# A decoder layer on one core: last norm and prompt attention restructured, operand tiles and one-hot tables spaced anew

## The chip, the cores and the metric
One NeuronCore of a Trainium2 chip runs the whole program. The metric is the device time of one execution in microseconds; lower is better. A core has five engines that run side by side and meet at semaphores: TensorE (PE, matrix products into PSUM), VectorE (DVE), ScalarE (ACT), GpSimd (POOL) and SyncE (SP, which here only issues DMAs).

## The reference
256 prompt tokens and 32 sample tokens (8 sequences of 4) pass one layer of width 2048; the 288 tokens are handled together. In outline:

```
z = x @ w_in + b_in                       # q (16 heads of 64), k and v (4), u, two gates
attn = sliding-window attention with sinks # window 128; prompt in two blocks of 128 queries
pool = windows of 2, 4, 8, 16 over u
tok = (sigmoid(g_pool) * pool @ w_pool + sigmoid(g_attn) * attn @ w_attn_br) @ w_out
h = layer_norm(ALPHA * x + tok) * g1 + b1
# PEER: per token and head the top 16 of 128 x 128 experts, gate = softmax of their scores
q = h @ w_query;  s = q . sub_keys;  idx, gate = top 16 of sums of top 16
peer = sum over chosen experts of gelu(h . peer_u[idx]) * gate * peer_v[idx]
y = layer_norm(ALPHA * h + peer) * g2 + b2
```

In prompt attention a query at position p sees the keys p-127 to p. For a block of 128 queries and the two key blocks (previous and own), query i sees offsets j > i of the previous block and j <= i of its own. The first query block has no previous keys. Everything is float32 at the interface.

## The kernel before
**Layout.** Activations lie transposed: feature on the partition, token along the row, so an activation of width 2048 is 16 tiles of 128 x 288. Each weight matrix comes as units of 128 output features with 16 tiles of 128 x 128. To keep float32 accuracy with the faster float32r products, each operand is split in a rounded part (hi) and the rest (lo), and a product is w_hi*x_hi + w_hi*x_lo + w_lo*x_hi: for a unit of 16 tiles 48 matmuls of 288 columns, in two halves of 24 (`product`, lines 1412, 1413, 1418). The PEER part is dense: gelu(h . u) for all 16384 experts, times a gate matrix that is zero where an expert isn't chosen, times peer_v.

**Order.** The units follow one another in one stream: u, kv, q, gates, pool, attn, out, query, peer_u (128 units), peer_v (128 units). SP loads raw weights into two slots in halves, ACT rounds them to w_hi (`hi`, line 734), POOL subtracts to w_lo (line 707), TensorE multiplies, ACT or DVE takes the result out of PSUM. Each engine has one written order; semaphores count what is done.

**Operand buffers.** a_hi and a_lo hold x, then the merged branches, then h; their tiles are T + 4 = 292 columns apart. b_hi and b_lo hold the pooled rows, the attention output, g1 times the residual for the query projection, and in peer_v the gated activations of two blocks; their tiles are TW = T + 8 = 296 apart. The query products read T + 2 = 290 columns, as two more columns hold g1 and b1.

**Prompt attention** runs between the products of the gates (`with pe.Fori(0, QG) as m` from line 1540 on): for each of 4 head groups six gate units, j = 0 to 5. Ahead of unit 0 TensorE computes scores of both query blocks (line 1551) into SB4. DVE masks and scales them and forms softmax separately for block 0 (128 keys) and block 1 (256 keys) (lines 1130 to 1137, `softmax`, `divide`), ACT takes the exponentials ahead of unit 1. Ahead of units 3, 4 and 5 TensorE turns one block of probabilities each (line 1562) in bank TB, ACT copies each out (line 859), and `values` multiplies with v ahead of unit 5 and after it. Before the first head group DVE copies the queries (`join_halves`, line 1085), after it has subtracted the sample's attention output.

**First norm.** The query products start on g1 * residual before the mean is known: `first_queries` takes tiles 0 to 13 of two units, `norm_sums` the sums between them, and then tiles 14 and 15. ACT's `hi("query", 0, 1)` for the third unit waits for the outs_done of the first.

**Gates' one-hots.** For each group of 4 tokens DVE writes tables of one-hot rows (`onehots`, 128 columns apart) and TensorE multiplies them, 4 matmuls of 256 columns ahead of each unit of 9 blocks of peer_u (line 1700).

**Last norm.** While the last peer_v units run, DVE adds each to R, and keeps sums of R and its squares (`norm_first`, n = 1); tile 15 comes last. Then `last_sums` on TensorE (lines 584 to 607): the mean of all tokens on every partition in LNP[0] from SUMF and tile 15, column sums in STAT with 96 partitions x 3, from which DVE computes 1/deviation (`norm_last`, lines 529 to 541), and RSTD, broadcast by a matmul with a diagonal. Centring (R - mean) is done by DVE for tiles 0 to 3 and by POOL for pairs of tiles 4 to 15 (line 562, from a copy MEAN that ACT makes); DVE scales all 16 by RSTD (line 551); the affine R * g2 + b2 is ACT's for tiles 0 to 12 (line 964) and DVE's for 13 to 15 (line 521). SP stores pairs of tiles in order (line 697).

Of the kernel before, what the change touches and what calls it, by code (L numbers as in the profile page):

```python
# [19 lines left out]
F32R = mybir.dt.float32r  # L20
# [5 lines left out]
P = 128  # L26
# [47 lines left out]
POOL_PAIRS = range(2, 8)  # L74
AFFINE = 13
# [23 lines left out]
TW = T + 8  # L99
# [4 lines left out]
for _name, _n in (("ident", 128), ("cos", T), ("sin", T), ("mask", 2 * WIN), ("smask", WIN + 4 * NS),  # L104
                  ("ratio", PG * 16), ("iota", 128)):
    CONST[_name] = (_c, _c + _n)
    _c += _n
# [11 lines left out]
def const_table():  # L119
# [24 lines left out]
    put("iota", np.arange(128)[None, :])  # L144
    return t
# [22 lines left out]
def layer(nc, xT, w_in, w_pool, w_attn, w_out, w_query, keysT, peer_u, peer_v, vecs, consts,  # L168
# [3 lines left out]
    with ctx:  # L172
# [36 lines left out]
        F = sb("F", [P, (212863 - 4 * (6 * KT * P + KT * T + 2 * KT * (T + 4) + 2 * KT * TW + VECS + CONSTS + P)) // 4 - 32])  # L209

# [46 lines left out]
        SP_, o = carve(o, 4, 2 * WIN)  # L257
# [26 lines left out]
        I1T, o_ab = carve(max(o, o_ab + 6 * TOKS * P), T)  # L284
# [15 lines left out]
        RP, RP1 = ps[0:TOK3, 4, 3:6], ps[0:TOK3, 4, 6:9]  # L300
        ONE, DIAG = GG[0:TOK3, 29, 0:P], GG[0:TOK3, 30, :].rearrange("p (c t) -> p c t", c=3)
# [6 lines left out]
        def V(name):  # L308
# [9 lines left out]
        w0_hi, w0_lo = sem("first_w_hi"), sem("first_w_lo")  # L318
        vec_in = sem("vec_in")
# [13 lines left out]
        h_pt, h_ptc, h_pv, h_oh, h_ol = (sem(n) for n in (  # L333
            "h_probs_turned", "h_probs_copied", "h_pv", "h_o_hi", "h_o_lo"))
        ln_pe, ln_dve, n_aff, n_hi, n_lo = (sem(n) for n in (
            "ln_pe", "ln_dve", "ln_scaled", "h_hi", "h_lo"))
        n_full, y_affine = sem("h_ready"), sem("y_affine_by_dve")
        ln_mean, ln_pcentred = sem("ln_mean"), sem("ln_centred_by_pool")
# [71 lines left out]
        def norm_first(ve, own, link, n, take, scale):  # L410
# [72 lines left out]
            low(KT - 1)  # L483

# [28 lines left out]
        def norm_last(ve, link):  # L513

            by_pool = [2 * p + j for p in POOL_PAIRS for j in range(2)]
            own_tiles = [e for e in range(KT) if e not in by_pool]

# [6 lines left out]
            def centre(e):  # L524
                ve.tensor_tensor(R[:, e, :], R[:, e, :], LNP[0], ALU.subtract).then_inc(ln_centred, 1)

# [4 lines left out]
            ve.wait_ge(ln_mean, 2)  # L531
            centre(own_tiles[0])
# [9 lines left out]
            for e in own_tiles[1:]:  # L542
                centre(e)

            ve.wait_ge(ln_pe, 3 + 4)
            for e in range(KT):
                if e in by_pool:
                    ve.wait_ge(ln_pcentred, by_pool.index(e) // 2 + 1)
                else:
                    ve.wait_ge(ln_centred, own_tiles.index(e) + 1)  # L550
                ve.tensor_tensor(R[:, e, :], R[:, e, :], RSTD, ALU.mult).then_inc(n_aff, 1)
                if e - 2 >= AFFINE:
                    affine(e - 2)
            for e in range(KT - 2, KT):
                affine(e)

        def norm_pool(pool):

            pool.wait_ge(ln_mean, 2)
            for p in POOL_PAIRS:  # L560
                r = R[:, 2 * p:2 * p + 2, :]
                pool.tensor_tensor(r, r, bc(MEAN, 1, 2), ALU.subtract).then_inc(ln_pcentred, 1)
# [22 lines left out]
        def last_sums(pe):  # L585
# [8 lines left out]
            sums = SUMF, SQF  # L594
            last = R[:, KT - 1, :], SQ[:, (KT - 1) % 2]
            pe.wait_ge(ln_dve, 3 + 3)
            pe.matmul(LNP[0], ones[:, :], SUMF, start=True, stop=False)
            for k in range(2):
                columns(k, sums[k], True)
            tile_shifted(pe, 1, KT - 1)  # L600
            pe.matmul(LNP[0], ones[:, :], last[0], start=False, stop=True)
            columns(0, last[0], False).then_inc(ln_pe, 1)
            pe.wait_ge(squared, 2 * KT)
            columns(1, last[1], False).then_inc(ln_pe, 1)

            pe.wait_ge(ln_dve, 3 + 4)
            pe.matmul(RSTD, ONE, DIAG.rearrange("p c t -> p (c t)"), start=True, stop=True).then_inc(ln_pe, 1)

# [13 lines left out]
        def _(sp):  # L622
# [69 lines left out]
            for e in range(0, KT, 2):  # L692
                if e < AFFINE:
# [1112 lines left out]
```

## Time and profile before

| | before |
|---|---|
| median of 3 runs | 2324.58 us (2323.92 to 2325.8) |
| profiled execution | 2323.83 us |
| its span | 2322.1 us |
| mean granted TensorE clock | 0.998 |
| busy: PE, DVE, ACT, POOL | 99%, 61%, 38%, 73% |

The span runs from the first to the last instruction; the execution's own time has 1.7 us more around it. Busy times are of one profiled execution. PE rows are matmuls, whose durations overlap (they are pipelined), so the distance from one row's start to the next is what an instruction costs, not its duration. A row with xN merges N like instructions.

### The profile page before, as it was taken

Reading aid. Unit: us, or ns where it says so; the run is one execution under the profiler, and the core shown is the slowest. Engines: PE = TensorE matmul, PEld = TensorE weight load, DVE = VectorE, ACT = ScalarE, POOL = GpSimd, SP = SyncE. Lnnn points to the kernel's source line nnn. Section 1 sums busy time; section 2 is a strip of 40 time slices with the busy share of each in tenths; the row PEclk is TensorE's granted clock in tenths of the full one; section 3 lists DMA queues with packets and bytes.
Section 4 is the critical chain, followed back from the end, with each engine's and each line's share of the span. In section 5 each row is a group of like instructions: output and inputs, shape, how many; then the busy total and the mean of one; then the engine's idle time right before and its main releaser. Section 6 shows DMA issues by size and latency. Waiting matters only on the chain.

```text
span 2322.1 us, 48204 instructions
## 1 busy us (share of the span) xinstructions
PE 2305.7 (99%) x17575; PEld 2297.9 (99%) x17575; DVE 1415.2 (61%) x2373; ACT 882.8 (38%) x1109; POOL 1699.5 (73%) x702
## 2 busy tenths in 40 slices
PE   9999999999999999999999999999999999999997
PEld 9999999999999999999999999999999999999997
DVE  3984554355569954656556540756666777666655
ACT  5444453345534443333333333333333333333334
POOL 4876677776677777767676767777777777777775
PEclk9999999999999999999999999999999999999999
DMA  7554445654445555666666668766666666666543
GB/s 255 168 199 146 145 145 204 220 170 151 150 163 191 191 188 184 218 214 208 217 207 214 210 217 260 273 210 204 207 215 220 217 207 209 206 204 215 199 164 114
DMA packets 141275, 458.25 MB, mean 197 GB/s; under 512 B 14448, under 2 KB 37232, under 8 KB 140656
## 3 DMA queue, kind: packets, MB, share of 16 engines
q1 hardware_dynamic: 116944, 416.42, 55.0%
q10 hardware_dynamic: 24264, 40.93, 4.8%
q8 instruction: 44, 0.72, 0.1%
q14 instruction: 23, 0.19, 0.0%
HBM read 416.40 MB, written 43.28 MB: 198 GB/s over the span
## 4 chain that ended last, share of the span: by engine, by line
PE 95%; DVE 4%; ACT 1%; issue 0%; DMA 0%; ACTq 0%; DVEq 0%
PE ps L1412 30%; PE ps L1413 30%; PE ps L1418 30%; PE ps L1700 1%; DVE F L1010 1%; PE ps L1453 1%; DVE F L1011 1%; PE ps L1626 1%; PE ps L1645 0%; DVE b_lo L1024 0%; PE ps L1460 0%; DVE R L1039 0%; PE ps L615 0%; ACT R L964 0%; PE ps L1551 0%; DVE b_hi L1023 0%
## 5 line engine op out<-in xcount | busy, mean ns | idle before, releaser
L707 POOL TENSOR_TENSOR w_lo<-raw,w_hi 128x1024 fp32r<-128x1024 f32 x692 | 1691.1, 2465 | 606.9 <-ACT w_hi L734 576.0
L734 ACT ACTIVATE w_hi<-raw 128x1024 fp32r<-128x1024 f32 x690 | 692.5, 1052 | 690.9 <-PE ps L1418 661.6
L1412 PE MATMUL ps<-a_hi,w_hi 128*128 128x288 f32 x3072 | 824.8, 295 | 0.0
L1413 PE MATMUL ps<-a_lo,w_hi 128*128 128x288 f32 x3072 | 822.6, 294 | 0.0
L1412 PE MATMUL ps<-b_hi,w_hi 128*128 128x288 f32 (+1 forms) x2432 | 656.7, 296 | 0.4 <-ACT w_hi L734 0.4
L1413 PE MATMUL ps<-b_lo,w_hi 128*128 128x288 f32 (+1 forms) x2432 | 655.5, 295 | 0.0
L1412 PEld LDWEIGHTS ps<-a_hi,w_hi 128*128 128x128 f32 x3072 | 577.7, 188 | 2.4 <-issue 2.2
L1413 PEld LDWEIGHTS ps<-a_lo,w_hi 128*128 128x128 f32 x3072 | 577.9, 188 | 0.1
L1418 PE MATMUL ps<-a_hi,w_lo 128*128 128x288 f32 x3072 | 467.3, 294 | 0.0
L1413 PEld LDWEIGHTS ps<-b_lo,w_hi 128*128 128x128 f32 x2432 | 457.9, 188 | 0.1
L1412 PEld LDWEIGHTS ps<-b_hi,w_hi 128*128 128x128 f32 x2432 | 456.9, 188 | 0.9 <-issue 0.8
L1418 PEld LDWEIGHTS ps<-a_hi,w_lo 128*128 128x128 f32 x3072 | 424.8, 188 | 0.0
L1418 PE MATMUL ps<-b_hi,w_lo 128*128 128x288 f32 (+1 forms) x2432 | 373.1, 295 | 0.0
L1418 PEld LDWEIGHTS ps<-b_hi,w_lo 128*128 128x128 f32 x2432 | 340.0, 188 | 0.2 <-POOL w_lo L707 0.2
L1358 DVE TENSOR_TENSOR R<-R,ps 128x288 f32<-128x288 f32 x240 | 103.1, 448 | 250.7 <-PE ps L1418 250.7
L906 ACT ACTIVATE F<-ps 128x288 f32<-128x288 f32 x128 | 52.5, 410 | 505.8 <-PE ps L1418 505.7
L1353 DVE TENSOR_TENSOR b_lo<-F,b_hi 128x288 fp32r<-128x288 f32 x128 | 170.9, 1335 | 4.4
L1323 DVE COPY F<-ps 128x512 f32<-128x512 f32 x72 | 49.8, 691 | 199.0 <-PE ps L1700 199.0
L1351 DVE TENSOR_TENSOR F<-F 128x288 f32<-128x288 f32 x128 | 120.7, 943 | 75.7 <-DMA F<-gate_scratch 68.8
L1352 DVE CAST b_hi<-F 128x288 fp32r<-128x288 f32 x128 | 154.7, 1208 | 4.4
L1331 DVE TENSOR_TENSOR g_stage<-ps,F 128x512 f32 (+1 forms) x72 | 81.2, 1127 | 0.1
L801 ACT ACTIVATE F<-ps,vec 128x288 f32 (+1 forms) x32 | 16.0, 501 | 110.6 <-PE ps L1418 110.6
(238 smaller groups left out, 1255.6 us busy)
## 6 DMA issues: line engine op xcount, KB each, us to landing
raw<-in_peer_u SPq DMA_DIRECT2D x256, 512.0 KB, 4.1
raw<-in_peer_v SPq DMA_DIRECT2D x256, 512.0 KB, 3.9
raw<-in_w_in SPq DMA_DIRECT2D x96, 512.0 KB, 3.9
gelu_scratch<-F ACTq DMA_DIRECT2D x32, 576.0 KB, 5.7
gate_scratch<-g_stage ACTq DMA_DIRECT2D x36, 512.0 KB, 5.8
F<-gelu_scratch SPq DMA_DIRECT2D x32, 576.0 KB, 5.8
raw<-in_w_out SPq DMA_DIRECT2D x32, 512.0 KB, 3.7
raw<-in_w_query SPq DMA_DIRECT2D x32, 512.0 KB, 3.7
```

The source lines that it names most:

```text
L707: pool.tensor_tensor(wl[:, j, s], raw[:, j, s], wh[:, j, s].bitcast(F32), ALU.subtract).then_inc(lo_ready, 1)
L734: act.activation(wh[:, k, s], raw[:, k, s], ACT.Copy).then_inc(hi_ready, 1)
L906: act.activation(ST[:, j // 4, j % 4, :], ps[:, j % 2, 0:T], ACT.Gelu).then_inc(ev_act, 1)
L1323: copied = own.inc(ve.tensor_copy(GS, both[:, :, 1, :]))
L1331: ve.tensor_tensor(to[:, :, :, TOKS * j:TOKS * j + TOKS].rearrange("p a e t -> p t (a e)"), both[:, :, 0, :], GS, ALU.add).then_inc(g_ev, 1)
L1351: link(ve.tensor_tensor(a, a, g, ALU.mult))
L1352: link(ve.tensor_copy(bh[:, 8 * s + e, 0:T], AB[:, s, e, :]))
L1353: ve.tensor_tensor(bl[:, 8 * s + e, 0:T], AB[:, s, e, :], bh[:, 8 * s + e, 0:T].bitcast(F32), ALU.subtract).then_inc(act_ready, 1)
L1358: ve.tensor_tensor(R[:, j, :], R[:, j, :], ps[:, ROT[(o + 2) % 4], 0:T], ALU.add).then_inc(ev_dve, 1)
L1412: pe.matmul(out, w, mh(k), start=(n == 0), stop=False)
L1413: pe.matmul(out, w, ml(k), start=False, stop=False)
L1418: last = pe.matmul(out, wl[:, slot, t * P:t * P + P], mh(k), start=False, stop=(n == len(tiles) - 1))
```

## The change
Pitches: b_hi and b_lo tiles 292 apart, one-hot tables 132 apart. The constants get a column `row` with the partition's number.

```diff
-TW = T + 8
+TW = T + 4
-              nc.sbuf_tensor("onehots", [P, 2, 3, TOKS, P], F32R) as OH):
-            pass
+              nc.sbuf_tensor("onehots", [P, 2, 3, TOKS, P + 4], F32R) as onehots):
+            OH = onehots[:, :, :, :, 0:P]
```

Prompt attention: the scores of the later query block against the previous and its own key block, each masked to a large negative number where invalid, are merged by a maximum into one block of 128 (PB[:, 1]); block 0 is PB[:, 0]. One softmax handles both. TensorE turns two blocks. DVE splits the second, after it is turned, into the part for the previous key block and that for the own one. The copy of the first head group's queries moves ahead of the sample's subtractions.

```diff
 # DVE, per head group m
+                in_window, upto = (bc(C("mask")[:, n * WIN:n * WIN + WIN], 1, 4) for n in range(2))
+                ve.wait_ge(h_scores, 2 * m + 3)
+                blocks = SB4[:, :, 0:3 * WIN].rearrange("p g (k n) -> p k g n", k=3)
+                for c in range(2):
+                    link(ve.scalar_tensor_tensor(out=PB[:, c], in0=blocks[:, 2 * c], scalar=SCALE, in1=upto, ...))
+                link(ve.scalar_tensor_tensor(out=blocks[:, 1], in0=blocks[:, 1], scalar=SCALE, in1=in_window, ...))
+                link(ve.tensor_tensor(PB[:, 1], PB[:, 1], blocks[:, 1], ALU.max))
+                link(ve.tensor_reduce(sx[0], PB, AX_X, ALU.max))
...
+                ve.tensor_tensor(PB, PB, bc(sx[3], 3, WIN), ALU.mult).then_inc(h_prob, 1)
+                ve.wait_ge(h_pt, 2 * m + 2)
+                link(ve.scalar_tensor_tensor(out=PS[:, 0], in0=bc(C("iota"), 1, 4), scalar=C("row"), in1=turned,
+                                             op0=ALU.is_lt, op1=ALU.mult))
+                ve.tensor_tensor(PS[:, 1], turned, PS[:, 0], ALU.subtract).then_inc(h_masked, 1)
 # ACT
-                    if j in (3, 4, 5):
-                        n = j - 3
-                        act.wait_ge(h_pt, 3 * m + n + 1)
-                        dst = (CS, PS[:, 0], PS[:, 1])[n]
-                        act.activation(dst, TB..., ACT.Copy).then_inc(h_ptc, 1)
+                        act.activation(PB, PB, ACT.Exp).then_inc(h_exp, 1)
+                        act.activation(SX[:, 1, :], SX[:, 1, :], ACT.Exp).then_inc(h_exp, 1)
+                    if j == 3:
+                        act.wait_ge(h_pt, 2 * m + 1)
+                        act.activation(CS, TB..., ACT.Copy).then_inc(h_ptc, 1)
 # TensorE
-                    if j in (3, 4, 5):
+                    if j in (3, 4):
+                        c = j - 3
+                        if c == 0:
+                            pe.wait_ge(h_prob, m + 2)
+                            pe.wait_ge(h_masked, m + 1)
+                        else:
+                            pe.wait_ge(h_ptc, m + 1)
                         for g in range(KVH):
-                            last = pe.transpose(TB[:, g * P:g * P + P], src[:, g, kb * P:kb * P + P], ident)
+                            last = pe.transpose(TB[:, g * P:g * P + P], PB[:, c, g], ident)
```

First norm: `hi` takes half_free; for the third query unit the first weight half waits for `q0_half`, which the last of the first `first_queries(0, early)` sets, and the second half for outs_done as before.

Last norm: the sum of all tiles is completed by DVE in SUMA. TensorE takes the column sums of SUMF, SQF and the last tile first, then the mean. Tiles 5, 8, 11, 12, 14 and 15 are centred by TensorE into PSUM (identity times R, plus -1/2048 times SUMA), tiles 0 to 2 by DVE, the others by POOL. RSTD is broadcast a second time into LNP[0], and ACT copies it to RS0 for the tiles centred in PSUM. The affines are shared anew, and the stores of tiles 0, 1, 14 and 15 are single, that of 14 by ACT.

```diff
+CENTRE_POOL = (range(3, 5), range(6, 8), range(9, 11), range(13, 14))
+CENTRE_PE = (5, 8, 11, 12, 14, 15)
+CENTRE_DVE = (0, 1, 2)
+BY_ACT, BY_POOL, BY_DVE = (0, *range(2, 8), 9, 11, 13), (1, 8, 10, 12, 14), (15,)
 # norm_first, end
+            if n == 1:
+                ve.wait_ge(ln_dve, 3 + 3)
+                tile_shifted(ve, 1, KT - 1)
+                ve.tensor_tensor(SUMA, SUMF, R[:, KT - 1, :], ALU.add).then_inc(sum_full, 1)
 # last_sums, TensorE
+            def centre(n):
+                pe.matmul(CEN[n], ident, R[:, CENTRE_PE[n], :], start=True, stop=False)
+                pe.matmul(CEN[n], NEG, SUMA, start=False, stop=True).then_inc(ln_tcentred, 1)
             pe.wait_ge(ln_dve, 3 + 3)
-            pe.matmul(LNP[0], ones[:, :], SUMF, start=True, stop=False)
+            columns(0, SUMF, True)
+            columns(1, SQF, True)
             tile_shifted(pe, 1, KT - 1)
-            pe.matmul(LNP[0], ones[:, :], last[0], start=False, stop=True)
+            columns(0, R[:, KT - 1, :], False).then_inc(ln_pe, 1)
             pe.wait_ge(squared, 2 * KT)
+            columns(1, SQ[:, (KT - 1) % 2], False).then_inc(ln_pe, 1)
+            pe.wait_ge(sum_full, 1)
+            pe.matmul(LNP[0], ones[:, :], SUMA, start=True, stop=True).then_inc(ln_pe, 1)
+            centre(0)
             pe.wait_ge(ln_dve, 3 + 4)
             pe.matmul(RSTD, ONE, DIAG..., start=True, stop=True).then_inc(ln_pe, 1)
+            pe.wait_ge(ln_centred, len(CENTRE_DVE))
+            pe.matmul(LNP[0], ONE, DIAG..., start=True, stop=True).then_inc(ln_pe, 1)
+            for n in range(1, len(CENTRE_PE)):
+                centre(n)
 # norm_last, DVE: scaling of a tile centred in PSUM
+                    ve.wait_ge(ln_tcentred, CENTRE_PE.index(e) + 1)
+                    ve.wait_ge(rstd_copied, 1)
+                    ve.tensor_tensor(R[:, e, :], CEN[CENTRE_PE.index(e)], RS0, ALU.mult).then_inc(n_aff, 1)
 # norm_pool: after the second pair affine(1), after the last centring affines 8, 10, 12, 14
+                pool.tensor_scalar(R[:, e, :], R[:, e, :], V("g2")[:, e:e + 1], V("b2")[:, e:e + 1],
+                                   ALU.mult, ALU.add).then_inc(y_pool, 1)
```

## Rows read from the trace of the kernel before
**Rows 1.** The page: busy time, share, instructions; and the chain's shares by engine.
```profile
PE 2305.7 (99%) x17575; PEld 2297.9 (99%) x17575; DVE 1415.2 (61%) x2373; ACT 882.8 (38%) x1109; POOL 1699.5 (73%) x702
...
PE 95%; DVE 4%; ACT 1%; issue 0%; DMA 0%; ACTq 0%; DVEq 0%
```
**Rows 2.** Timeline of PE, peer_u: start us, us, engine, line, op, out<-in, count.
```profile
1391.37 1.22 PE L1418 MATMUL ps<-a_hi,w_lo 128*128 128x288 f32 x8
...
1489.44 1.21 PE L1418 MATMUL ps<-a_hi,w_lo 128*128 128x288 f32 x8
```
**Rows 3.** Timeline of PE, attention projection (first two) and peer_v (last two).
```profile
378.64 1.22 PE L1418 MATMUL ps<-b_hi,w_lo 128*128 128x288 f32 x8
...
426.35 1.22 PE L1418 MATMUL ps<-b_hi,w_lo 128*128 128x288 f32 x8
...
1492.60 1.22 PE L1418 MATMUL ps<-b_hi,w_lo 128*128 128x288 f32 x8
...
2303.96 1.22 PE L1418 MATMUL ps<-b_hi,w_lo 128*128 128x288 f32 x8
```
**Rows 4.** Timeline of PE, the two halves of one query unit.
```profile
554.27 1.24 PE L1418 MATMUL ps<-b_hi,w_lo 128*128 128x290 f32 x8
...
557.51 1.25 PE L1418 MATMUL ps<-b_hi,w_lo 128*128 128x290 f32 x8
```
**Rows 5.** Timeline of PE, one group of gate matmuls in peer_u.
```profile
906.94 0.63 PE L1700 MATMUL ps<-onehots 128*128 128x256 f32 x4
907.41 0.29 PE L1412 MATMUL ps<-a_hi,w_hi 128*128 128x288 f32 x1
```
**Rows 6.** Timeline of PE, one group of transposes, second head group.
```profile
255.50 0.60 PE L1562 MATMUL ps<-cst,F 128*128 128x128 f32 x4
255.85 0.38 PE L1412 MATMUL ps<-a_hi,w_hi 128*128 128x288 f32 x1
```
**Rows 7.** Timeline of DVE, softmax of the second head group.
```profile
236.51 0.69 DVE L1130 SCALAR_TENSOR_TENSOR F<-ps,cst 128x512 f32<-128x512 f32 x1 [0.46 <-PE ps L1551]
...
239.19 2.32 DVE L1055 TENSOR_TENSOR F<-vec,F 128x4 f32<-128x4 f32 x1
...
245.95 2.50 DVE L1085 COPY F<-R 32x288 f32 x8
...
256.14 3.18 DVE L1064 TENSOR_TENSOR F<-F 128x1024 f32<-128x1024 f32 x1
```
**Rows 8.** Waits of PE: line and what ended them, us, times, longest.
```profile
PE ps L1551 <- DVE F L1085: 0.9, 1, 0.9
PE ps L1412 <- ACT w_hi L734: 0.4, 1, 0.4
```
**Rows 9.** Timelines of PE, DVE, ACT and POOL at the end.
```profile
2305.01 0.65 PE L597 MATMUL ps<-F,ones 128*128 128x288 f32 x2
2305.50 1.10 PE L590 MATMUL ps<-ones,F 128*96 128x1 f32 x12
2306.46 0.73 PE L601 MATMUL ps<-R,ones 128*128 128x288 f32 x2
...
2310.26 0.75 PE L607 MATMUL ps<-F 96*128 96x288 f32 x2 [2.13 <-DVE F L541]
...
2308.54 0.15 DVE L534 SCALAR_TENSOR_TENSOR F<-ps,F 96x3 f32<-96x3 f32 x1
...
2309.76 0.45 DVE L541 TENSOR_TENSOR F<-cst,ps 96x288 f32<-96x288 f32 x1
...
2311.22 5.99 DVE L551 TENSOR_TENSOR R<-R,ps 128x288 f32<-128x288 f32 x16
...
2311.70 6.85 ACT L964 ACTIVATE R<-R,vec 128x288 f32<-128x288 f32 x13 [2.77 <-DVE R L551]
...
2308.15 8.21 POOL L562 TENSOR_TENSOR R<-R,F 128x576 f32<-128x576 f32 x6 [9.76 <-ACT F L959]
```
**Rows 10.** Table by stretch at the end: busy of each engine, granted clock, DMA.
```profile
2311.00:2312.00 1.00, 0.02 (x1) 0.00 (x0) 1.00 (x4) 0.30 (x1) 1.00 (x1) 0.50 0.00 0
```

More of the change, by code:

```diff
@@ L144, in const_table @@
     put("iota", np.arange(128)[None, :])
+    put("row", np.arange(P)[:, None])
     return t
@@ L300, in layer @@
         RP, RP1 = ps[0:TOK3, 4, 3:6], ps[0:TOK3, 4, 6:9]
+        SUMA, NEG = GG[:, 21, :], GG[:, 31, 0:P]
+        CEN = [ps[:, b, 0:T] for b in (0, 1, 2, 5, 3, 4)]
         ONE, DIAG = GG[0:TOK3, 29, 0:P], GG[0:TOK3, 30, :].rearrange("p (c t) -> p c t", c=3)
@@ L895, in _ @@
             for l in range(1, NHALF):
-                hi("query", l - l % 2, l % 2)
+                hi("query", l - l % 2, l % 2, half_free=q0_half if l == 1 else None)
                 ev_query(l - 1)
@@ L1114, in _ @@
                 .then_inc(s_prob, 1)
+            join_halves(QS, lambda r, half: R[r, half:half + 1, :]).then_inc(h_q, 1)
             ve.wait_ge(s_oh, 2)
@@ L1118, in _ @@
                     .then_inc(s_ol, 1)
[L1121 removed]
             with ve.Fori(0, QG) as m:
[L1123 to L1137 removed]
+                own.start(m, 10)
@@ new lines, in _ @@
+                link(ve.scalar_tensor_tensor(out=blocks[:, 1], in0=blocks[:, 1], scalar=SCALE, in1=in_window,
+                                             op0=ALU.mult, op1=ALU.add))
+                link(ve.tensor_tensor(PB[:, 1], PB[:, 1], blocks[:, 1], ALU.max))
+                sx = [SX[:, n, :].rearrange("p (c g) -> p c g", c=2) for n in range(4)]
+                link(ve.tensor_reduce(sx[0], PB, AX_X, ALU.max))
+                link(ve.tensor_tensor(sx[0], sx[0], sink, ALU.max))
+                ve.tensor_tensor(sx[1], sink, sx[0], ALU.subtract).then_inc(h_sm, 1)
@@ new lines, in _ @@
+                ve.tensor_tensor(PB, PB, bc(sx[0], 3, WIN), ALU.subtract).then_inc(h_sm, 1)
+                join_halves(QS, lambda r, half: R[r, bass.ds(2 * m + 2 + half, 1), :]).then_inc(h_q, 1)
+                ve.wait_ge(h_exp, 2 * m + 2)
+                link(ve.tensor_reduce(sx[2], PB, AX_X, ALU.add))
+                link(ve.tensor_tensor(sx[2], sx[2], sx[1], ALU.add))
+                link(ve.reciprocal(sx[3], sx[2]))
+                ve.tensor_tensor(PB, PB, bc(sx[3], 3, WIN), ALU.mult).then_inc(h_prob, 1)
@@ L1652, in _ @@
                 pe.wait_ge(ev_dve, DVE_EV0["out"] + KT - 1 + j)
-                first_queries(j, early)
+                last = first_queries(j, early)
                 if j == 0:
+                    last.then_inc(q0_half, 1)
                     norm_sums(pe)
```

147 lines of the change are left out of this document (70 added, 77 removed).

## The prediction
> **What bounds the kernel now.** I read the page's busy shares and its chain of waits first. TensorE is busy for 99% of the span and makes up 95% of the chain [rows 1], so away from the end of the program a change counts only as far as it moves TensorE: fewer columns, less time per instruction, or a gap closed. DVE (61%) and POOL (73%) have room.
>
> I then read TensorE's timeline for the pace of the weight products. A half product is 24 matmuls of 288 columns; the eight w_lo matmuls that end one print as one row, so two such rows and the number of half products between them give the pace. With operands from a_hi and a_lo (292 columns apart) in the two last peer_u blocks, 31 half products lie between the rows: 1489.44 - 1391.37 = 98.07 us, 3.1635 each [rows 2]. With b_hi and b_lo (296 apart), the attention projection has 15 in 47.71 us, 3.181 each; peer_v has 255 in 811.36 us, from which I take 0.5 for the two fp32 matmuls of the last norm's first mean (L597's pair in the rows of the tail), leaving 3.180 [rows 3]. So b costs 16.4 ns more per half product, 0.7 ns per matmul. Both stretches with b show it, with quite different work beside them, and both take weights from the same slots as a's products do. What they share is the b buffer: I read the difference as belonging to it.
>
> The query products stream 290 columns of b: 557.51 - 554.27 = 3.24 us per half product [rows 4]. Two columns more on 24 matmuls should add 48 x 0.458 = 22 ns at a's pace per column; the row shows about 59 over 3.181. Some 37 ns come from how this operand lies or ends. Address matters there, and it can go the bad way too.
>
> **b tiles 292 columns apart.** a already lies so. If the pitch makes the difference, b's 308 half products (256 peer_v, 16 attention, 32 query, about 4 pooling) lose 16.4 ns each: 308 x 0.0164 = 5.05 us, all on the path. Bounds: nothing, and against us, 37 ns more each (the query's excess), 11.4 us. I take 5.05, the nearest measured buffer. It isn't certain, since the extra constant column also moves b's start, and pitch and start can't be separated here.
>
> The Trainium skill speaks against this saving: SBUF — State Buffer, section "SBUF: two separate sides", says that only the port pair shared by DVE and GpSimd contends and that TensorE waits on nobody. By that rule pitch would change nothing; it is rival 1. The 16.4 ns between rows of one instruction shape is what speaks against it.
>
> **One-hot tables 132 apart.** Four gate matmuls of 256 columns take 907.41 - 906.94 = 0.47 us, 0.1175 each [rows 5]. At a's pace 256 columns should take 0.1172. Nothing is left to gain, so I take 0; bounds are a's and b's difference, 0.7 ns either way on 288 matmuls, 0.2 us.
>
> **Prompt attention.** The two key blocks of the later query block are merged (each key offset is valid in just one), so TensorE turns two groups of probabilities per head group instead of three. A group of four transposes delays the next product by 0.35 us and makes its first matmul about 0.1 longer [rows 6]: 0.45 us, times 4 head groups, 1.8 us. Bounds 0.35 and 0.55 per group, 1.4 to 2.2 us.
>
> DVE's work becomes one chain, and the first turn now waits for all of it. At 1024 or 512 elements a row it is: four operations of 0.69 = 2.8; reduce 1.2; two small ones up to 1.1 and 2.3; subtract 1.2; eight copies 2.5; after the exponential, reduce 1.2, add 1.5, reciprocal 0.2, multiply 3.2; with 0.5 of links 17.7 us. From 236.51 [rows 7] it ends at 254.2; TensorE turns at 255.50. The cover is 1.3 us per head group; without it TensorE would wait with its whole queue behind. ACT's exponentials come at the same point of its order and take one table load as before; it has one 1024-element pass instead of a 512 and a 1024, and one copy instead of three. The new mask operations on DVE (2 x 0.7) follow the second turn and are wanted only after the sixth product, two products or 12.7 us later. Free.
>
> The stall ahead of the first head's scores, 0.9 us for the query copies (L1085) [rows 8], goes: these now stand ahead of DVE's wait for the sample output, where DVE only waits for ACT. Next late would be DVE's two subtractions there, which today are finished before the copies. 0.9 us.
>
> **First norm, early conversion.** ACT converts the first weight half of the third query unit as soon as those tiles are used, behind its norm_act, with one more first_queries call and the late ones still ahead on TensorE (42 + 12 matmuls, 7 us). TensorE's 0.4 us wait for it [rows 8] goes, and the w_lo half comes 1 us sooner, which also takes some 0.15 of lateness away. 0.55 us; bounds 0.3 and 0.7. The second half's conversion ends 1 us after the release and is wanted 3 us after it.
>
> **The last norm.** Times are on the clock of before. Now: two mean matmuls over SUMF (0.49) and two over the last tile (0.5) stand in front of the column sums; DVE starts on the variance at 2308.54, gets the diagonal going at 2309.76, TensorE broadcasts from 2310.26, the 16 scalings start at 2311.22 at 0.37 each, and ACT's 13 affines, from 2311.70, are what ends last, at 2318.55 [rows 9]. From there to the span's end are 3.55 us: two queued stores, then the landing.
> After: the four mean matmuls are behind both sums, so the variance starts at about 2307.0 and the scalings at 2309.7, 1.5 us sooner. SUMA adds 0.45 on DVE at 2305.75, hidden beside the column sums. The full mean costs TensorE 0.48 and is read by ACT near 2307.6, so POOL still starts near 2308.1. POOL (six pairs in 8.21 us, so 0.70 a tile) finishes tiles 3, 4 at 2309.5, 6, 7 at 2310.9, affine 1 at 2311.6, 9, 10 at 2313.0, 13 at 2313.7: each at or ahead of its scaling. TensorE centres six tiles with four passes of 0.24 us each: the first right after the mean, the other five from 2310.4, the last ready at 2315.3; DVE wants tile 15 at 2315.2. DVE ends near 2316.0 with its own affine. ACT's ten affines and one copy end at 2316.1. POOL's affines of 8, 10, 12, 14 end at 2316.5: this is last. Its store is alone on ACT's queue, so 3.2 us instead of 3.55: end 2319.8 against 2322.1, 2.2 us with rounding down. What is not in the trace is POOL's affine with two per-partition operands: at half of 0.70 DVE and ACT set the end, a gain of 2.8; at 1.40 each the last is ready at 2320.0, a loss of 1.1. I take the middle, as a one-input pass over half a pair's columns.
> The 13 stores' bytes are unchanged; they now start some 1.5 us sooner.
>
> **Sum.** 5.05 + 0 + 1.8 + 0.9 + 0.55 + 2.2 = 10.5 us. The profiled execution took 2323.83 (its span 2322.1 and 1.7 around it); the median of the runs is 0.75 above. 2323.83 - 10.5 = 2313.3, and on the scale of the medians 2314.1.
>
> **Rivals.** 1. *Pitch does nothing.* b keeps 3.180 us and 5.05 of the gain goes: 2319.2. For it: a's and b's phases also differ in how tiles are paired with weights. Against: pairing differs between peer_v and the query too and neither reaches a's pace. 25%.
> 2. *Slower: b's reads get worse.* Tiles now start off even places and some may behave as the 290-column reads do, 37 ns more per half product: 308 x 0.037 = 11.4 against the 5.45 of everything else, 2323.83 - 5.45 + 11.4 = 2329.8, on the medians' scale 2330.5. It decides from 18 ns per half product on. a at this very pitch speaks against it. 5%.
> 3. *The tail's clock.* TensorE's granted clock is 0.50, the 1.2 GHz level, from 2311 on, after it had stood idle for 2.1 us [rows 10]. If it falls there still, the centring passes double to 1.9 us a tile: tile 15 is ready near 2319.4, scaled and made affine by 2320.2, the end 2323.4, a loss of 1.3 instead of 2.2 gained: 2317.6. Against: TensorE now has the broadcast and centring where it idled. 8%.
> The Trainium skill, TensorE: Matmul & The Clock Gate, section "Part 1: The HAM clock gate", has the rate follow how busy the engine has recently been, which leans to the full rate here.
> 4. *The one DVE chain is late* by 2 us or more in each head group and the transposes' gain turns into a wait of 8 us in all: about 2321. 4%.
>
> **The numbers.** The forecast, 2314.1, has 58%, its own range 2311.5 to 2316.5. 0.2% is 4.65 us, so faster means below 2319.9. Faster: nearly all of the forecast (0.57), half of rival 1, whose 2319.2 lies beside the limit (0.125), rival 3 (0.07): 0.77. Slower: rival 2, 0.05. Within: 0.18. The range 2310.5 to 2320.5 takes the forecast, rival 3 and most of rival 1, and leaves out rivals 2 and 4 with the edges.
>
> **What would show it.** Step one: the w_lo rows of peer_v 3.16 us apart instead of 3.18. Attention: two L1562-like groups a head group, no wait ahead of them, no 0.9 us wait before the scores. Norm: no 0.4 us gap at the third query unit. Tail: scalings begin 1.5 us nearer to the last product, a centring pass takes 0.24 us with the clock at 1.00, and the stretch from the last w_lo row to the span's end shrinks from 18.1 to about 15.9 us. The prediction is wrong if the b rows stay at 3.18, or if POOL's affine passes take over a microsecond.

## The result and the profile after

The changed kernel takes 2319.68 us (median; 2319.39 to 2320.21), the kernel before in the same comparison 2324.19: ratio 0.9981, interval 0.9974 to 0.9987. That is 4.5 us or 0.19% less, where 10.5 us less were forecast. The sign was right; the size was less than half. The time lies beside rival 1's 2319.2, but, as the experiments show, not by rival 1's mechanism.

To find where the missing 6 us are, I take each phase from the start of its first product matmul to the start of the next phase's, in the two profiled executions:

```
us                 before   after   change   forecast
to the first loop   31.38   31.67   +0.29      0
u, kv, q           101.81  101.82    0         0
gates + attention  230.50  227.86   -2.64     -2.7
pool, attn          63.72   64.05   +0.33     -0.3
out, first queries 117.23  116.61   -0.62     -0.4 to -0.5
query              100.21   99.05   -1.16     -0.6
peer_u (gates' tables) 845.64 847.53 +1.89     0
peer_v             814.53  814.43   -0.10     -4.2
from there to the end 17.04 15.08   -1.96     -2.2
```

Two rows are far off: peer_v and peer_u. All the rest is within 0.7 us. The changes add up to 4.0 us, the difference of these two executions; the medians differ by 4.5, and where the other 0.5 is likely to lie is said at the end of this section. The timeline of TensorE, peer_v's first two blocks, changed kernel (start us, duration, engine, line, operation; answers to [rows 3]):

```profile
1490.69 1.22 PE L1478 MATMUL ps<-b_hi,w_lo 128*128 128x288 f32 x8
...
1538.09 1.22 PE L1478 MATMUL ps<-b_hi,w_lo 128*128 128x288 f32 x8
1541.26 1.22 PE L1478 MATMUL ps<-b_hi,w_lo 128*128 128x288 f32 x8
...
1589.25 1.23 PE L1478 MATMUL ps<-b_hi,w_lo 128*128 128x288 f32 x8
```

Between the first two rows are 15 half products, and between the last two as well. The first block reads b's tiles 0 to 7: 47.40 / 15 = 3.160 us each, as good as a's 3.1635 in [rows 2], and even a little better. The second block reads tiles 8 to 15: 47.99 / 15 = 3.199, 19 ns worse than before. The 14 blocks behind them alternate in the same way. What one half of the buffer gains, the other gives back; the mean, 3.180, is the old one. The attention projection reads tiles 8 to 15 only, and it became slower throughout, 48.00 / 15 = 3.200 against 3.181:

```profile
376.33 1.23 PE L1478 MATMUL ps<-b_hi,w_lo 128*128 128x288 f32 x8
...
424.33 1.23 PE L1478 MATMUL ps<-b_hi,w_lo 128*128 128x288 f32 x8
```

The units with gate matmuls, changed kernel:

```profile
903.15 0.64 PE L1760 MATMUL ps<-onehots 128*128 128x256 f32 x4
...
909.97 0.64 PE L1760 MATMUL ps<-onehots 128*128 128x256 f32 x4
```

They are 6.82 us apart. Before, the group that follows the one in [rows 5] was 6.79 after it. There are 72 such units; at 27 ns more each they make the 1.9 us of peer_u.

The prompt attention did what it should. DVE's chain of the second head group (first and last two of it):

```profile
235.44 1.42 DVE L1173 SCALAR_TENSOR_TENSOR F<-ps,cst 128x512 f32<-128x512 f32 x2 [0.46 <-PE ps L1611]
...
246.36 2.18 DVE L1187 TENSOR_TENSOR F<-F 128x8 f32<-128x8 f32 x1
...
248.81 3.14 DVE L1189 TENSOR_TENSOR F<-F 128x1024 f32<-128x1024 f32 x1
```

It takes 251.95 - 235.44 = 16.5 us, where 17.7 were summed from [rows 7], and TensorE's first turn stands at 254.43, 2.5 us later. Nothing waits. TensorE's waits in the changed kernel have neither of the two lines of [rows 8]:

```profile
PE ps L1505 <- DVE ones L1022: 1.5, 1, 1.5
PE ps L634 <- DVE R L550: 0.3, 1, 0.3
PE ps L1562 <- DVE F L1119: 0.3, 1, 0.3
PE ps L632 <- DVE F L547: 0.3, 1, 0.3
```

The end, against [rows 9]: timelines of PE, DVE, ACT and POOL, changed kernel.

```profile
2301.95 1.23 PE L1478 MATMUL ps<-b_hi,w_lo 128*128 128x288 f32 x8
2303.02 1.10 PE L611 MATMUL ps<-ones,F 128*96 128x1 f32 x12
...
2306.98 0.75 PE L632 MATMUL ps<-F 96*128 96x288 f32 x2 [0.28 <-DVE F L547]
2308.07 0.75 PE L634 MATMUL ps<-F 96*128 96x288 f32 x2 [0.34 <-DVE R L550]
2308.66 0.65 PE L617 MATMUL ps<-R,cst 128*128 128x288 f32 x2
...
2313.03 0.65 PE L618 MATMUL ps<-F 128*128 128x288 f32 x2
...
2307.94 1.90 DVE L564 TENSOR_TENSOR R<-R,ps 128x288 f32<-128x288 f32 x5
...
2313.72 0.46 DVE L558 TENSOR_TENSOR R<-ps,F 128x288 f32<-128x288 f32 x1 [0.22 <-PE ps L618]
2314.21 0.43 DVE L532 TENSOR_SCALAR R<-R,vec 128x288 f32<-128x288 f32 x1
...
2309.24 4.76 ACT L1000 ACTIVATE R<-R,vec 128x288 f32<-128x288 f32 x9
...
2311.81 2.37 POOL L574 TENSOR_SCALAR R<-R,vec 128x288 f32<-128x288 f32 x4
```

From the last w_lo row to the first scaling pass 7.26 us before and 5.99 now. POOL's affine, which no row of before had, takes 2.37 / 4 = 0.59 us. POOL is done at 2314.18 and ACT at 2314.00; DVE's last scaling waits 0.22 us for TensorE's sixth centred tile and ends last, at 2314.64 with its affine. From that row (2301.95) to the span's end are 16.15 us against 18.14: 2.0 us less, for 2.2 forecast.

The profiled execution of before had a short end. In two other traces of kernels with before's last norm (pitch_alone and shift_alone, below) the granted clock falls to 0.50 while TensorE still waits for DVE, and the broadcast takes 1.33 us instead of the 0.75 in [rows 9]. pitch_alone:

```profile
2305.76 1.33 PE L607 MATMUL ps<-F 96*128 96x288 f32 x2 [2.13 <-DVE F L541]
```

From the first matmul of the last norm to the end these take 17.46 and 17.45 us, where this execution of before takes 17.04 and the changed kernel 15.08. Against them the new last norm is worth 2.4 us. That probably makes up most of the 0.5 between traces and medians, but the medians' executions have no trace that shows it.

### The profile page after: what moved, and what is told of

Read it like the earlier page. It is cut to its first block, busy times and chain, and to the rows that moved or that the text cites. A ratio compares the mean times of both kernels' runs of the same rounds, so it can differ in the third digit from the quotient of the medians.

```text
span 2318.1 us, 48161 instructions
## 1 busy us (share of the span) xinstructions
PE 2311.2 (100%) x17583; PEld 2302.0 (99%) x17583; DVE 1394.8 (60%) x2356; ACT 875.3 (38%) x1091; POOL 1698.2 (73%) x705
## 4 chain that ended last, share of the span: by engine, by line
PE 95%; DVE 4%; issue 0%; ACT 0%; ACTq 0%; DVEq 0%
PE ps L1472 30%; PE ps L1478 30%; PE ps L1473 30%; PE ps L1760 1%; DVE F L1052 1%; PE ps L1513 1%; DVE F L1053 1%; PE ps L1685 1%; PE ps L1704 0%; DVE b_lo L1066 0%; PE ps L1520 0%; DVE R L1081 0%; PE ps L644 0%; DVE b_hi L1065 0%; PE ps L1611 0%; DVE F L1056 0%
## 5 line engine op out<-in xcount | busy, mean ns | idle before, releaser
L843 ACT ACTIVATE F<-ps,vec 128x288 f32 (+1 forms) x32 | 16.1, 502 | 112.0 <-PE ps L1478 111.9
```

## The experiments

The theory after the result, called A in the expectations: a half product's cost hangs on the addresses that it reads, and b's start counts as much as its pitch. The change moves both: the new column of constants, rounded up, shifts b and everything behind it by 32 bytes, so b starts at 96 modulo 256 bytes instead of 64, and so do the one-hot tables. The rival, B: the two levels come from the traffic of other engines beside blocks of either parity, or the pitch has no worth in the layer at all.

**b296: the pitch of b undone.**
```diff
-TW = T + 4
+TW = T + 8
```


> The changed kernel with b_hi's and b_lo's tiles 296 columns apart again; all else as changed. In the changed kernel's trace peer_v's half products take 3.160 us where they read b's tiles 0 to 7 and 3.200 where they read 8 to 15, against 3.184 and 3.176 before; the attention projection (tiles 8 to 15) went from 3.181 to 3.200. Theory A (the cost hangs on each tile's start address, so pitch only deals the costs out anew): all back near 3.180, attention 0.3 us less, query about 1.2 us more, peer_v the same in sum: the whole 0.5 to 1.5 us slower than the changed kernel. Theory B (the two levels come from what runs beside blocks of either parity, not from the address): the two levels 3.160 and 3.200 stay.

2320.80 us, ratio to before 0.9986 (0.9977 to 0.9996): 1.1 us above the changed kernel. The two levels by block are gone; half products now alternate within a unit, 3.192 and 3.175, mean 3.183. That is what A expected in kind, and B's two levels by block did not stay. The sum lies in A's range by luck, though: the query products lose 0.3 us, not 1.2, and peer_v loses 1.0 where A had it unchanged (815.40 instead of 814.43). The attention projection gains its 0.3. The two levels aren't before's 3.184 and 3.176 either, though the pitch is before's: in this stretch what differs is the start.

**oh128: the tables' pitch undone.**
```diff
-              nc.sbuf_tensor("onehots", [P, 2, 3, TOKS, P + 4], F32R) as onehots):
+              nc.sbuf_tensor("onehots", [P, 2, 3, TOKS, P], F32R) as onehots):
```


> The changed kernel with the one-hot tables 128 columns apart again. A unit of peer_u with its four gate matmuls took 6.793 us before and 6.820 in the changed kernel. If the spacing of the tables is the cause, 72 units lose 0.027 us each: 1.9 us faster than the changed kernel, about 2317.8. If it is something else (DVE's writes, or the rest of the change), it stays at 2319.7.

2319.33 us (0.9980, 0.9971 to 0.9990), so 0.35 us under the changed kernel and not 1.9. Gate units take 6.813: the tables' pitch accounts for 7 of the 27 ns. The expectation missed, and left 20 ns for something else.

**both_old: both pitches undone.**
```diff
-TW = T + 4
+TW = T + 8
-              nc.sbuf_tensor("onehots", [P, 2, 3, TOKS, P + 4], F32R) as onehots):
+              nc.sbuf_tensor("onehots", [P, 2, 3, TOKS, P], F32R) as onehots):
```


> The changed kernel with both spacings as before (296 and 128): prompt attention, early conversion and last norm alone. By the traces these are worth 2.6 + 0.5 + 2.0 = 5.1 us, so 2319.1. If the two pitches together were worth their cost, this would be above 2319.7.

2320.49 us (0.9983, 0.9974 to 0.9993), 3.7 us under before, not 5.1. With both pitches as before, half products still take 3.183 on average and gate units 6.813. Of the change's edits that touch these stretches the shift by 32 bytes is what is left; shift_alone, below, tests it by itself. Four of the ten executions also had a lower mean clock (last section), which raises this median by some 0.3 us.

**sweep: TensorE alone, the start moved in steps of 16 bytes.** The whole layer is left out; TensorE runs on zeros alone. The part that matters most:
```diff
+            for n in range(64):
+                for _ in range(2):
+                    half_product(n, 4 * n, 4 * n, 384)
+                mark()
```


> No layer at all: TensorE alone runs half products (24 float32r matmuls of 288 columns on zeros, weights 512 bytes apart) with nothing beside it, and zeros are stored as output. First 64 starts of the moving tiles 16 bytes apart, the tiles 1536 bytes apart so that all eight lie alike against their weights; then pitches 288 to 320 with 16 starts each; then pairs of one-hot tables 128 to 160 columns apart with 8 starts; then pitch 292 with 290 columns. Theory A (address against weights): the cost swings with the start by some 20 ns per half product or more, with a period of a power of two of bytes, and repeats the 3.160 and 3.200 us of the changed kernel for tiles 128 bytes apart. Theory B (traffic beside it): flat within 3 ns. Theory C (alignment of the start to 32 or 64 bytes alone): period 32 or 64 bytes.

Between two `mark` rows (a matmul of 4 columns) lie two half products whose eight moving tiles all have the same start. Timeline of TensorE, sweep; starts of 48, 112 and 48 + 256 bytes:

```profile
55.54 0.17 PE L221 MATMUL ps<-m_hi,w_hi 128*128 128x4 f32 x1
55.57 0.38 PE L229 MATMUL ps<-m_hi,w_hi 128*128 128x288 f32 x1
55.78 0.29 PE L230 MATMUL ps<-m_lo,w_hi 128*128 128x288 f32 x1
...
61.89 0.17 PE L221 MATMUL ps<-m_hi,w_hi 128*128 128x4 f32 x1
...
81.17 0.17 PE L221 MATMUL ps<-m_hi,w_hi 128*128 128x4 f32 x1
87.73 0.17 PE L221 MATMUL ps<-m_hi,w_hi 128*128 128x4 f32 x1
...
158.91 0.17 PE L221 MATMUL ps<-m_hi,w_hi 128*128 128x4 f32 x1
165.26 0.17 PE L221 MATMUL ps<-m_hi,w_hi 128*128 128x4 f32 x1
```

6.35 us at 48 bytes, 6.56 at 112, and 6.35 again 256 bytes further. The mean distance between starts of matmuls, in ns, for all sixteen starts and the four rounds of 256 bytes:

```
start      0     16     32     48     64     80     96    112    128    144    160    176    192    208    224    240
0 +    131.64 133.66 135.13 131.77 133.49 132.98 133.55 136.02 135.13 132.83 135.02 133.26 135.06 135.00 134.98 133.83
256 +  133.34 133.66 135.15 131.79 133.49 132.98 133.57 136.04 135.15 132.81 135.02 133.23 135.04 135.00 134.96 133.83
512 +  133.34 133.68 135.13 131.77 133.49 132.98 133.55 136.02 135.13 132.83 135.02 133.26 135.06 135.00 134.98 133.83
768 +  133.34 133.66 135.15 131.79 133.49 132.98 133.57 136.04 135.15 132.81 135.02 133.23 135.04 135.00 134.96 133.83
```

The pattern repeats to 0.03 ns with a period of 256 bytes, swings by 4 ns a matmul, and has no other engine beside it. The very first place stands apart because no mark runs ahead of it: the first matmul behind a mark takes some 0.21 us (55.57 to 55.78), which adds 1.8 ns to each of the other means. Without that matmul the costs are 129.9 to 134.2 ns, and the first place takes 131.6 in all four rounds. Alignment to 32 or 64 bytes alone (theory C) is out: 48 and 176 differ, as do 32 and 64. So is B's traffic as the only cause of such a swing.

Two more parts of this run bear on the argument; both leave out the first matmul behind a mark. With tiles 292 columns apart, sixteen starts 32 bytes apart gave 3.158 to 3.177 us per half product and nowhere the changed kernel's 3.200: that half of the expectation missed. By the order of allocation the weights here lie 128 bytes off the layer's, modulo 256, which is why the next run takes the layer's own addresses. And 290 columns instead of 288, at the same pitch and start, cost 44 to 91 ns more per half product at every start. So the excess of the query products over 22 ns is not a matter of one bad place.

**sweep2: the same at the layer's own addresses.** The layer is left out again.
```diff
+            for pitch in (292, 296, 300, 304):
+                for n in range(8):
+                    for s in range(2):
+                        v_units(s, 8 * n, pitch)
+                        mark()
```


> Again TensorE alone on zeros, no layer, zeros stored. Now the weights, a_hi and a_lo lie at the very addresses of the layer, and a buffer b is read as peer_v reads it (both halves s = 0, tiles 0 to 7, and s = 1, tiles 8 to 15, four half products each) at pitches 292, 296, 300 and 304 and eight starts 32 bytes apart; then gate matmuls on tables 128, 132, 136 and 144 columns apart at eight starts, each followed by a unit of peer_u. If the start address modulo 256 bytes is the whole cause, the places that the layer's kernels used give the layer's numbers with no other engine at work: pitch 296 at before's start 3.184 and 3.176 us for the two halves of a weight slot; pitch 296 at the changed start 3.192 and 3.175; pitch 292 at the changed start 3.160 for s = 0 and 3.200 for s = 1; tables 128 apart at before's start 6.793 us a unit, at the changed start 6.813, tables 132 apart there 6.820. If other engines' traffic has a part, these will be missed by more than 5 ns.

Timeline of TensorE, sweep2, pitch 292 at the changed start, s = 0 and then s = 1:

```profile
237.86 1.22 PE L237 MATMUL ps<-b,w_lo 128*128 128x288 f32 x8
241.02 1.22 PE L237 MATMUL ps<-b,w_lo 128*128 128x288 f32 x8
...
250.71 1.23 PE L237 MATMUL ps<-b,w_lo 128*128 128x288 f32 x8
253.91 1.23 PE L237 MATMUL ps<-b,w_lo 128*128 128x288 f32 x8
```

3.16 and 3.20 us apart, the changed kernel's two levels. The other places that a layer kernel had used were hit as well (at pitch 296 the two numbers are half products that alternate within a unit, for all tiles; at 292 tiles 0 to 7 come first; a tables row is one unit with its gate matmuls):

```
b pitch, start mod 256     TensorE alone, us        in the layer, us
296, 64 (before)           3.184 / 3.176            3.184 / 3.176
296, 96 (b296)             3.192 / 3.175            3.192 / 3.175
292, 96 (changed)          3.160, tiles 8-15 3.200  3.160, 3.200
292, 64                    3.160, tiles 8-15 3.167  not yet run
292, 160                   3.173, tiles 8-15 3.147  not yet run
tables 128, 96             6.812                    6.813
tables 132, 96             6.826                    6.820
tables 128, 64             6.785                    6.793
```

b's places agree to the nanosecond, the tables' within 8 (second of two units; the first still carries the mark). For the other places the table is a forecast. The run has one more place that matters: b at pitch 292 and a's own start, 128. There half products took 3.163 to 3.174 us with tiles 0 to 7, and 3.163 and 3.197 in turn with tiles 8 to 15, while a itself, with each tile at its own weights, takes 3.1635. So even the same start and pitch don't give b a's pace; peer_v pairs each tile with two weight tiles in turn, the products on a with one.

**pitch_alone: the kernel before with b's pitch only.**
```diff
-TW = T + 8
+TW = T + 4
```


> The kernel before with one edit: b_hi's and b_lo's tiles 292 columns apart; their start (64 modulo 256 bytes) and the tables stay. Theory A (start addresses modulo 256 bytes set each half product's cost): TensorE alone at these addresses took 3.160 us for tiles 0 to 7 and 3.167 for 8 to 15 against 3.180 before, so peer_v loses 256 x 0.0165 = 4.2 us and the whole stands at 2319.5 or a little under. Theory B (pitch 292 is worth nothing in the layer, as the changed kernel's peer_v seems to say): 2324.2.

2319.74 us (0.9981, 0.9971 to 0.9990), 4.5 us under before. This one line gives as much as the whole change. Timeline of TensorE, peer_v's first two blocks:

```profile
1492.08 1.22 PE L1418 MATMUL ps<-b_hi,w_lo 128*128 128x288 f32 x8
...
1539.48 1.21 PE L1418 MATMUL ps<-b_hi,w_lo 128*128 128x288 f32 x8
1542.65 1.22 PE L1418 MATMUL ps<-b_hi,w_lo 128*128 128x288 f32 x8
...
1590.15 1.22 PE L1418 MATMUL ps<-b_hi,w_lo 128*128 128x288 f32 x8
```

47.40 / 15 = 3.160 and 47.50 / 15 = 3.167, as TensorE alone took there. peer_v is 810.55 us long against 814.53, 4.0 less; attention projection and query have 0.2 less each.

**shift_alone: the kernel before with the unused extra column only.**
```diff
-                  ("ratio", PG * 16), ("iota", 128)):
+                  ("ratio", PG * 16), ("iota", 128), ("row", 1)):
```


> The kernel before with only the constants' unused extra column, which moves b, the tables and all behind them by 32 bytes. Theory A: half products of peer_v 3.192 and 3.175 us (mean 3.1834 against 3.180), units with gate matmuls 6.813 against 6.793: 0.9 + 1.4 = 2.3 us slower, 2326.5. Theory B: 2324.2.

2326.13 us, ratio 1.0007 with an interval (0.9998 to 1.0017) that holds 1, so the times alone don't prove it. Its runs lie between 2325.7 and 2326.5, those of before have their median at 2324.25, and the trace has the forecast steps: peer_v 815.40 instead of 814.53, peer_u 847.06 instead of 845.64, 2.3 us in sum. The query products become 0.5 us faster (99.72 instead of 100.21), so the net is 1.8, and the medians differ by 1.9. The gate units:

```profile
900.01 0.64 PE L1700 MATMUL ps<-onehots 128*128 128x256 f32 x4
906.82 0.63 PE L1700 MATMUL ps<-onehots 128*128 128x256 f32 x4
```

They are 6.81 us apart. The gate matmuls are only 6 ns of it. The product behind them reads a_hi and a_lo, which did not move, and yet takes longer. First w_hi row to last w_lo row of such a unit, shift_alone:

```profile
900.48 0.29 PE L1412 MATMUL ps<-a_hi,w_hi 128*128 128x288 f32 x1
...
905.77 1.21 PE L1418 MATMUL ps<-a_hi,w_lo 128*128 128x288 f32 x8
```

and before, from 907.41 in [rows 5]:

```profile
912.68 1.21 PE L1418 MATMUL ps<-a_hi,w_lo 128*128 128x288 f32 x8
```

5.29 us against 5.27. From the product's second matmul to its last all 72 units take 6.080 us here and 6.060 before; nearly all units without gate matmuls ahead take 6.070 in both. So the pace of a product also hangs on what ran just ahead of it. One constant column that nobody reads makes TensorE slower.

**base64: the changed kernel, b started where it was before.**
```diff
-        cst = sb("cst", [P, CONSTS])
-        ones = sb("ones", [P, P])
...
         bl = sb("b_lo", [P, KT, TW], F32R)
+        cst = sb("cst", [P, CONSTS])
+        ones = sb("ones", [P, P])
```


> The changed kernel with the constants and the ones allocated behind b, so that b starts at 64 modulo 256 bytes as before instead of 96; the tables stay where the change put them. Theory A: peer_v's half products 3.160 (tiles 0 to 7) and 3.167 (8 to 15) instead of 3.160 and 3.200, attention's 3.167 instead of 3.200: 4.2 + 0.5 us faster than the changed kernel, about 2315.0. Theory B: 2319.7.

2315.49 us (0.9962, 0.9948 to 0.9976), 4.2 us under the changed kernel. peer_v is 810.55 us, attention projection 50.67 instead of 51.20; the query products lose 0.6 us of what they had gained (99.64 instead of 99.05), so 290 columns prefer the changed start. Pitch and restructuring add up once the shift is taken out.

**best: and the tables put back.**
```diff
-        with (nc.sbuf_tensor("arena_head", [P, head], F32),
-              nc.sbuf_tensor("onehots", [P, 2, 3, TOKS, P + 4], F32R) as onehots):
+        with (nc.sbuf_tensor("arena_head", [P, head + 56], F32),
+              nc.sbuf_tensor("onehots", [P, 2, 3, TOKS, P], F32R) as onehots):
```


> The same, and the one-hot tables 128 columns apart at a start of 64 modulo 256 bytes, as in the kernel before: units of peer_u with gate matmuls 6.793 us instead of 6.820, 72 x 0.027 = 1.9 us more: about 2313.1.

2313.89 us (0.9954, 0.9937 to 0.9970): the fastest, 10.4 us under before and 5.8 under the changed kernel. peer_u is back at 845.63. It is within 0.3 us of the forecast for the change, 2314.1, because here the forecast's two assumptions hold: b at a pace like a's, and gate units that cost what they did. That it is so close is partly luck: the pitch is worth 0.65 us less than forecast and the early conversion 0.5 more.

**restruct: attention, early conversion and last norm at before's pitches and starts.**
```diff
 # on top of best
-TW = T + 4
+TW = T + 8
```


> The changed kernel's prompt attention, early conversion and last norm alone: pitches 296 and 128, and b and the tables put back to the starts that they had before (64 modulo 256 bytes). Theory A: without the 2.3 us that the shift by 32 bytes costs (shift_alone), this is both_old less 2.3: about 2318.2, half products of peer_v at 3.184 and 3.176, gate units at 6.793; the three restructurings together are worth 6 us or a little less. Theory B (the restructurings are worth only the 3.7 us that both_old showed): 2320.5.

2318.32 us (0.9975, 0.9965 to 0.9984), 5.8 under before, for the 6 expected. By phases: attention 2.6, the stretch from out to the end of query 1.1, the last norm 2.0. The restructurings were worth what they promised; the shift hid a part of it. That the 2318.2 of the expectation came out is partly luck: the shift costs a net 1.9 us by the medians, not 2.3, and both_old's median carries some 0.3 of lower clock.

**base160: b at a start that no layer kernel had used.**
```diff
 # on top of best
+        sb("gap", [P, 24])
         bh = sb("b_hi", [P, KT, TW], F32R)
```


> The fastest kernel so far (pitch 292, tables 128 apart at 64 modulo 256 bytes) with b started at 160 instead of 64, a place that no kernel of the layer has used. TensorE alone took 3.173 us a half product for tiles 0 to 7 and 3.147 for 8 to 15 there, against 3.160 and 3.167. Theory A: peer_v 256 x 0.0035 = 0.9 us less (809.7 instead of 810.5), attention 16 x 0.020 = 0.3 us less; in all 2312.9 against 2313.9, the query products' 290 columns unknown.

The pad ahead of the tables shrinks by as much, so that they stay at 64. 2314.37 us (0.9957, 0.9940 to 0.9974), not faster; going by the executions at full clock alone (two of four here, three of four of best) it is slower by 0.3. Tiles 0 to 7 take 3.173 us as TensorE alone did, but in peer_v 8 to 15 take 3.160, not 3.147; peer_v is 811.0 instead of 809.7. In the attention projection the same tiles take 3.147, and pooling and attention projection gained their 0.3 together (63.16 instead of 63.49). In peer_v's last block the level changes on the way:

```profile
2248.49 1.21 PE L1479 MATMUL ps<-b_hi,w_lo 128*128 128x288 f32 x8
...
2257.97 1.22 PE L1479 MATMUL ps<-b_hi,w_lo 128*128 128x288 f32 x8
2259.03 0.65 PE L594 MATMUL ps<-F,ones 128*128 128x288 f32 x2
...
2261.64 1.21 PE L1479 MATMUL ps<-b_hi,w_lo 128*128 128x288 f32 x8
...
2296.26 1.21 PE L1479 MATMUL ps<-b_hi,w_lo 128*128 128x288 f32 x8
```

Three half products ahead of the last norm's two early matmuls (L594) take 9.48 / 3 = 3.160 us, the eleven behind them 34.62 / 11 = 3.147, what TensorE alone took, with the same tiles and weight slots and the other engines at work as ahead. So one place has two levels, and the sweep is a guide to within some 13 ns. What ran just ahead is the likely cause of which level it is, as with the gate units in shift_alone; that was not tested by a run of its own.

## Why the prediction was wrong

*The step that failed is "b tiles 292 columns apart", 5.05 us.* Its reading of the profile was right: 16 ns per half product belong to the buffer, not to the traffic, and pitch 292 at the old start does give b a's pace (pitch_alone: peer_v 4.0, the attention projection and the query products 0.2 each, 4.4 for 5.05). Some of that is luck: at a's own start b would not have had it, as sweep2 shows. What failed is the line after it. The prediction saw that the constant column moves b's start, wrote that pitch and start can't be separated, and then took the number of a buffer with another start as if only the pitch counted. a starts at 128 modulo 256 bytes, b started at 64, the changed b at 96. The cost goes by start and pitch together; at 96 the tiles 8 to 15 lie at the bad places. Measured: peer_v -0.1, attention projection +0.3, query products about -0.7, so 0.5 us gained in place of 5.05.

*The second failed step is the tables' 0.* Its bounds, 0.2 us either way, were worked out from the pace per column, and missed that the tables are moved too, and that the units behind them are affected (the product on the unmoved a takes 20 ns more): +1.9 us, 1.4 of it from the shift (20 ns a unit) and 0.5 from the pitch (7 ns a unit). A resource that no row shows (placement) was bounded by rows at one placement only.

*Prompt attention, 1.8 + 0.9*: measured 2.64 in that phase. One group of turns less per head group shortens the unit by 0.44 us, and the wait for the query copies is gone. DVE's chain was 1.2 us shorter than summed and was covered by 2.5 us rather than 1.3.

*Early conversion, 0.55*: about 1.1 in restruct (0.60 up to the third query unit, 0.47 behind). The mechanism held. The size was short: not only did the 0.4 us wait go and the w_lo gaps of that unit (one interval of 290 and one of 238 ns among its matmuls), the units behind it also run some 10 ns shorter (7.126 and 7.134 us instead of 7.140), for which no run shows the cause.

*Last norm, 2.2*: measured 1.96 against the profiled execution of before, 2.4 against the two traces in which its broadcast ran at the lower clock. Scalings start 1.27 us sooner instead of 1.5, POOL's affine is cheaper than taken (0.59, not 0.70), and what ends last is TensorE's centring with DVE behind it, not POOL. The misses offset each other.

*Rivals.* Rival 1 has nearly the measured time, by a mechanism that is false: the pitch is worth 4.4 us, and the shift and the tables take it back. Rival 2's mechanism is half true: some of b's tiles did get worse, by 19 ns, at just the pitch at which a is good; it was given 37 ns on all of them. That 37 ns was no measure of a bad place: in sweep two more columns cost 44 to 91 ns at every start. Of rival 3 the profiled execution of the changed kernel shows nothing; other kernels show the fall, as told below. Rival 4 did not come: DVE's chain ended 2.5 us ahead of its use.

The Trainium skill's rule, that TensorE waits on no other engine at SBUF (SBUF — State Buffer, "SBUF: two separate sides"), agrees with the runs: with all other engines idle the b places of before, b296, the changed kernel and pitch_alone cost the same to the nanosecond, and in base160 the missing 13 ns came back while the other engines worked on. That was no ground to call the pitch worthless, since the cost arises without any rival at the memory.

## What to carry to other kernels

When TensorE is the bound, the address of its operands is a parameter of its own: with identical instructions at one pitch, 24 matmuls took between 3.160 and 3.200 us by their start modulo 256 bytes. A change that allocates anything ahead of such a buffer has to be read as a change of placement, and a buffer that runs well is no evidence for another unless start, pitch, the pairing with weights and what runs ahead agree. Sweep placements with TensorE alone, at the kernel's own addresses and in its own order of tiles, pin the starts, and measure the winner in the kernel: one place in five came out 13 ns off.

## What was not expected of the hardware

*A period of 256 bytes, and a memory of what ran ahead.* With all tiles at like starts and weights 512 bytes apart, the cost of a matmul on 288 float32r columns repeats every 256 bytes of the start to 0.03 ns and spans 129.9 to 134.2 ns once the first matmul behind a mark is left out. It is not the address alone: at pitch 304 in sweep two starts 256 bytes apart took 3.186 and 3.160 us per half product, the product on a takes 6.060, 6.070 or 6.080 us by what stands ahead of it, and base160's tiles 8 to 15 change theirs within a block. How the weights' own start enters, and what in the memory or the engine does it, was not tried.

*The clock can fall right behind the column sums.* In both_old's profiled execution TensorE's granted clock is 0.50 (the 1.2 GHz level) around 2306 to 2308. Table by stretch (us busy of PE, PEld, DVE, ACT, POOL; then granted clock, DMA share, GB/s):

```profile
2304.00:2306.00 2.00, 2.00 (x17) 1.80 (x17) 1.06 (x6) 0.40 (x2) 0.00 (x0) 0.83 0.00 0
2306.00:2308.00 2.00, 2.00 (x5) 1.43 (x5) 1.88 (x7) 0.41 (x1) 1.50 (x2) 0.50 0.00 0
2308.00:2310.00 2.00, 2.00 (x8) 1.45 (x8) 1.11 (x4) 0.62 (x2) 1.46 (x2) 0.82 0.00 0
```

Just before, TensorE ran the column sums, 24 matmuls with a single moving column, for 2 us. The full mean, the first centring and the broadcast then go at half pace, and the end takes 16.1 us instead of 15.1. The changed kernel has the same order and the full clock there:

```profile
2306.00:2308.00 2.00, 1.46 (x5) 0.49 (x4) 1.90 (x8) 0.18 (x1) 1.74 (x2) 1.00 0.00 0
```

Over the timed executions a mean clock of 0.999 instead of 1.0 goes with about 1 us more: none of 17 of the changed kernel and none of 10 of restruct, 3 of 10 of b296, 4 of 10 of oh128 and of both_old, 1 of 5 of base64, 1 of 4 of best, 2 of 4 of base160. It is rival 3's effect at another place, with a price of 1.0 us for 3.5, and it blurs the medians of these runs by a few tenths. Which execution gets it was not tested.
